# The last 528 columns of a hybrid decoder layer, cut in 512 and 16 instead of twice 264

## The edit

The last two units are 512 and 16 columns instead of 264 and 264, for the first projection, the GLU, the gates and the up projection of the last block. In the up projection each kind has two PSUM banks and two tiles of its own: banks 0 and 1 and rl for unit 0, banks 2 and 3 and 16 columns each of sgs for the 16 columns. The waits go by the same unit of two feature groups back, instead of two units back. The wait ahead of bank 3 in the down projection is now for the last relu.

```diff
-UNITS = [(0, 512), (512, 512), (1024, 512), (1536, 264), (1800, 264)]
+UNITS = [(0, 512), (512, 512), (1024, 512), (1536, 512), (2048, 16)]
 BLOCKS = [(0, 512), (512, 512), (1024, 512), (1536, 528)]
-BUNITS = [[(0, 512)], [(0, 512)], [(0, 512)], [(0, 264), (264, 264)]]
+BUNITS = [[(0, 512)], [(0, 512)], [(0, 512)], [(0, 512), (512, 16)]]
...
+    def up_out(mi, u):
+
+        if u:
+            return PS[2 + mi % 2], sgs[:, 16 * (mi % 2):16 * (mi % 2) + 16]
+        return PS[mi % 2], rl[mi % 2]
...
-                        tt(hid[:, mi, t0:t0 + n], rl[j % 2][:, 0:n], rl[j % 2][:, 0:n], ALU.mult)
+                        r = up_out(mi, u)[1]
+                        tt(hid[:, mi, t0:t0 + n], r[:, 0:n], r[:, 0:n], ALU.mult)
...
-                        if j >= 2:
-                            s.wait_ge(dve_done, at("dve", "hid", *prev[j - 2]))
-                        func(rl[j % 2][:, 0:n], PS[j % 2][:, 0:n], AF.Relu, bias=c_["b_up"][:, mi:mi + 1])
+                        if mi >= 2:
+                            s.wait_ge(dve_done, at("dve", "hid", bi, mi - 2, u))
+                        bank, r = up_out(mi, u)
+                        func(r[:, 0:n], bank[:, 0:n], AF.Relu, bias=c_["b_up"][:, mi:mi + 1])
...
-                            if j2 >= 2:
-                                t.wait_ge(act_done, at("act", "up", bi, *units[j2 - 2]))
-                            elif j2 == 0:
+                            if mi >= 2:
+                                t.wait_ge(act_done, at("act", "up", bi, mi - 2, u))
+                            elif mi == 0 and u == 0:
...
-                                j = mm(PS[j2 % 2][:, 0:n], w[k][0][:, ml * 128:ml * 128 + 128], x1T[:, k, t0:t0 + n], k == 0, k == 7)
+                                j = mm(up_out(mi, u)[0][:, 0:n], w[k][0][:, ml * 128:ml * 128 + 128], x1T[:, k, t0:t0 + n], k == 0, k == 7)
...
                         elif kg == 0 and c == 4:
-                            t.wait_ge(dve_done, at("dve", "pl", bi - 1, 1, 3))
+                            t.wait_ge(act_done, at("act", "up", *last_up))
```

More of the change, by code:

```diff
@@ L1122, in _ @@
                 join()
-                j = 0
                 todo = len(TILES[bi + 1]) if bi < 3 else 0
@@ L1129, in _ @@
                         now[0] = "side"
-                        tt(hid[:, mi, t0:t0 + n], rl[j % 2][:, 0:n], rl[j % 2][:, 0:n], ALU.mult)
+                        r = up_out(mi, u)[1]
+                        tt(hid[:, mi, t0:t0 + n], r[:, 0:n], r[:, 0:n], ALU.mult)
                         dve.mark("hid", bi, mi, u)
-                        j += 1
                     now[0] = "main"
@@ L1372, in _ @@
             for bi in range(4):
-                j = 0
-                prev = []
                 for mi in range(32):
@@ L1377, in _ @@
                         s.wait_ge(pe_done, at("pe", "up", bi, mi, u))
-                        prev.append((bi, mi, u))
-                        if j >= 2:
-                            s.wait_ge(dve_done, at("dve", "hid", *prev[j - 2]))
-                        func(rl[j % 2][:, 0:n], PS[j % 2][:, 0:n], AF.Relu, bias=c_["b_up"][:, mi:mi + 1])
+                        if mi >= 2:
+                            s.wait_ge(dve_done, at("dve", "hid", bi, mi - 2, u))
+                        bank, r = up_out(mi, u)
+                        func(r[:, 0:n], bank[:, 0:n], AF.Relu, bias=c_["b_up"][:, mi:mi + 1])
                         act.mark("up", bi, mi, u)
-                        j += 1
                 for _, behind in down_order(bi):
@@ L1719, in _ @@
             for bi in range(4):
-                units = [(mi, u) for mi in range(32) for u in range(len(BUNITS[bi]))]
-                j2 = 0
+                last_up = (bi, 31, len(BUNITS[bi]) - 1)
                 for cg in range(8):
@@ L1735, in _ @@
                                     t.wait_ge(w[k][1], w[k][2])
-                                if j2 == 0 and k % 2:
+                                if mi == 0 and u == 0 and k % 2:
                                     t.wait_ge(dve_done, at("dve", "x1T", bi, k))
-                                j = mm(PS[j2 % 2][:, 0:n], w[k][0][:, ml * 128:ml * 128 + 128], x1T[:, k, t0:t0 + n], k == 0, k == 7)
+                                j = mm(up_out(mi, u)[0][:, 0:n], w[k][0][:, ml * 128:ml * 128 + 128], x1T[:, k, t0:t0 + n], k == 0, k == 7)
                             done(j, "up", bi, mi, u)
-                            j2 += 1
                     pe.mark("group", gi - 1)
@@ L1761, in branch @@
                     elif n == 0:
-                        t.wait_ge(act_done, at("act", "up", bi, *units[-1]))
+                        t.wait_ge(act_done, at("act", "up", *last_up))
                     else:
```

## What the kernel has to compute

```python
z = x @ w_in + b_in
u_a, z_b, gate_a, gate_b = jnp.split(z, [...], axis=-1)
y_a = y * jax.nn.sigmoid(y @ w_glu + b_glu)          # y: GELU of the S5 scan's output
u_b, v_b = jnp.split(jax.nn.gelu(z_b), 2, axis=-1)
y_b = u_b * spatial_mix(layer_norm(v_b))
merged = sigmoid(gate_a) * (y_a @ w_branch_a) + sigmoid(gate_b) * (y_b @ w_branch_b)
x1 = layer_norm(DN_ALPHA * x + merged @ w_out + b_out)
ff = jnp.square(jax.nn.relu(x1 @ w_up + b_up)) @ w_down + b_down
ple = sigmoid(x1 @ w_ple_gate + b_ple_gate) * (p @ w_ple)
x2 = layer_norm(DN_ALPHA * x1 + ff + ple)
```

## The kernel as it stood

| | before |
|---|---|
| time, median of 2 runs | 1123.08 us (1120.48 to 1125.67) |
| the profiled execution: time, span | 1120.08 us, 1118.5 us |
| spans of the 8 cores | 1111.9 to 1118.5 us |
| granted TensorE clock, by core | 0.940 to 0.947 |
| busy: TensorE | 961.6 us (86%) |
| busy: VectorE | 711.2 us (64%) |
| busy: ScalarE | 289.9 us (26%) |
| chain that ended last: TensorE, VectorE, DMA | 72%, 11%, 6% |

### Profiler output for the unedited kernel

One profiled execution on the slowest core, in us unless ns is written; L12 is line 12 of the kernel. 1 busy time (PEld: TensorE's weight loads), 2 busy tenths in 40 slices (PEclk: granted clock), 3 DMA queues, 4 the chain that ended last, 5 costly groups with the idle time before them and its releaser, 6 DMA issues.

```text
span 1118.5 us, 17817 instructions; the slowest of 8 cores (1111.9 to 1118.5 us)
## 1 busy us (share of the span) xinstructions
PE 961.6 (86%) x5657; PEld 489.9 (44%) x5746; DVE 711.2 (64%) x1143; ACT 289.9 (26%) x440; POOL 125.3 (11%) x169
## 2 busy tenths in 40 slices
PE   1489937687679999877999999999998999999991
PEld 0145523354435444633444444444443445774440
DVE  7879986487245555834684486854776855840448
ACT  0254524344342212222200233001330002540000
POOL 9004530000000011000010020100101000100003
PEclk9789968899889999988999999999999999999996
DMA  9977998411753658178634469244593333563202
GB/s 154 155 91 76 114 112 100 73 28 30 103 97 46 162 57 95 28 166 202 189 108 120 102 172 272 75 118 110 134 258 101 114 109 91 183 194 105 85 30 78
DMA packets 98560, 129.64 MB, mean 116 GB/s; under 512 B 7011, under 2 KB 88803, under 8 KB 97958
## 3 DMA queue, kind: packets, MB, share of 16 engines
q1 hardware_dynamic: 79894, 91.71, 28.6%
q0 software_dynamic: 18576, 36.78, 26.6%
HBM read 154.38 MB, written 25.54 MB: 161 GB/s over the span
## 4 chain that ended last, share of the span: by engine, by line
PE 72%; DVE 11%; issue 6%; DMA 6%; ACT 2%; SPq 1%; DVEq 0%; POOL 0%; ACTq 0%; POOLq 0%
PE psa L1397 47%; PE psb L1397 23%; DMA ring<-sc_w_up 4%; DVE strm L581 1%; DVE dd L586 1%; DVE k L581 1%; ACT CAp L1189 1%; SPq L366 1%; DVE lst L606 1%; PE psa L1712 1%; DMA o_y<-strm 1%; DMA strm<-x_tok 1%; DVE dd L590 1%; PE psb L1432 1%; DVE strm L590 1%
## 5 line engine op out<-in xcount | busy, mean ns | idle before, releaser
L1397 PE MATMUL psa<-x1T,ring 128*128 128x512 bf16 (+1 forms) x1264 | 232.6, 342 | 12.9 <-DMA ring<-sc_w_up 11.1
L1397 PE MATMUL psb<-ring,hid 128*128 128x512 bf16 x1001 | 227.0, 379 | 1.4 <-issue 0.2
L1397 PEld LDWEIGHTS psa<-x1T,ring 128*128 128x128 bf16 x1280 | 121.8, 98 | 123.3 <-issue 27.4
L1397 PEld LDWEIGHTS psb<-ring,hid 128*128 128x128 bf16 x1024 | 99.2, 98 | 118.6 <-issue 1.7
L581 DVE TENSOR_TENSOR hid<-rl 128x512 bf16<-128x512 f32 (+1 forms) x160 | 94.0, 587 | 86.8 <-ACT rl L1192 84.8
L1192 ACT ACTIVATE rl<-psa,cst 128x512 f32<-128x512 f32 (+1 forms) x160 | 96.7, 604 | 152.7 <-PE psa L1397 146.7
L1192 ACT ACTIVATE pgt<-pgt 128x512 f32<-128x512 f32 (+1 forms) x34 | 21.4, 629 | 315.6 <-DVE pgt L581 315.6
L1192 ACT ACTIVATE sig<-psa,bhalf 128x512 f32<-128x512 f32 (+1 forms) x100 | 60.2, 604 | 143.6 <-PE psa L1397 136.9
L581 DVE TENSOR_TENSOR pgt<-psa,bpg 128x512 f32<-128x512 f32 (+1 forms) x34 | 23.5, 691 | 92.9 <-PE psa L1397 92.5
L1397 PE MATMUL psa<-xJ,Wub 128*128 128x512 bf16 (+1 forms) x158 | 38.8, 413 | 45.7 <-DMA xJ<-xT 32.2
L530 POOL TENSOR_SCALAR lrs<-lmv 128x1 f32<-128x1 f32 (+1 forms) x34 | 15.2, 447 | 454.3 <-DVE lmv L610 454.3
(11 more groups left out here) (196 smaller groups left out, 1175.0 us busy)
## 6 DMA issues: line engine op xcount, KB each, us to landing
ring<-sc_w_up SPq DMA_DIRECT2D x128, 256.0 KB, 5.3
ring<-sc_w_down SPq DMA_DIRECT2D x128, 256.0 KB, 4.2
sc_w_up<-w_up POOLq DMA_DIRECT2D x8, 1024.0 KB, 44.3
sc_w_down<-w_down POOLq DMA_DIRECT2D x16, 512.0 KB, 15.4
strm<-x_tok SPq DMA_DIRECT2D x16, 512.0 KB, 9.0
o_y<-strm SPq DMA_DIRECT2D x16, 512.0 KB, 5.7
xJ<-xT POOLq DMA_DIRECT2D x3, 1024.0 KB, 25.9
Wgb<-w_in POOLq DMA_DIRECT2D x2, 1024.0 KB, 31.4
```

The costliest lines, as they stand in the source:

```text
L1397: return t.matmul(out, lhsT=lhsT, rhs=rhs, start=start, stop=stop, **kw)
```

## On the chip

The edit cost 1.2% of the run time.

The changed kernel takes 1135.76 us (median of 11 runs), the one before 1121.02 us beside it (median of 10). The ratio is 1.0122 with a 95% interval of 1.0106 to 1.0138: slower by 1.2%, 13.7 us. In some executions of either kernel the cores of one die or of both ran slower at a lower granted clock, so the ratio is that of the means without them (the medians have them in), and further down, where too few others are left, no ratio is given and rows come from cores without it. 1128 us were predicted, with a range up to 1134.

The account below looks back on a forecast made before the run. TensorE was taken to bound the kernel where the pieces are used most. Up projection 1.9, other pairs 1.1, gaps 0.5 and gates' end 2 us summed to +5.5 us, giving 1128 us, range 1121 to 1134 us.

Parts of the forecast that it names:

- The up projection: Up projection of the last block: a 512 and 16 pair costs 241 ns, 7 more than before; 256 pairs, +1.9 us.
- The end of the gates: Gates' end: layer-norm steps and small operations fall behind the last large piece, ending near 479 instead of 473.84 us; +2 us counted.
- 2 us of the 5: Gates' end into block 0: weight ring loads start with TensorE's gate end, which moves less than VectorE's; +2 us counted.
- The remaining pairs: Gates, GLU and first projection: 240 pairs, some 150 on TensorE's path, +1.1 us; possible short gaps add +0.5 us.
- 0.5 us for gaps: 16-column pieces that wait and signal every 0.2 us may leave short gaps: +0.5 us.
- The way to the other side: Not slower: block 0 ring waits swallow the gates' delay, hidden 16-column matmuls save 4.6 us; 1119 us, no separate chance given.

## Afterwards

### Why the prediction was wrong

The kernel became 13.7 us slower where 5.5 were forecast. The direction was right, and so was that it stays within 2%; the size was not.

**The up projection: right.** It was priced at 241 ns for a pair of 512 and 16 columns against 233.6 for two of 264, 1.9 us in all. It measured 241.1 ns and 1.93 us, with this part of the change alone as well as with all of it. The kernel with this part alone was 0.29% slower (0.16 to 0.41%, or 1.8 to 4.6 us). Short and long pieces had banks of their own there, and no wait of TensorE appeared.

**The end of the gates: the mechanism was seen and the delay then cut down; this is the step that failed.** Meant are the gate units with m from 4 to 7, called the late gates here, beside which VectorE takes the steps of the first layer norm. The forecast had VectorE finish its last layer-norm step 5 us later, because the steps are handed out one per unit and four of them come behind TensorE's last long unit. Counted from the first w_out matmul it finished 6.5 us later (76.55 to 83.06 us on core 4). Then the forecast said that TensorE's end of the gates would move less and with it the loads of the weight ring, and counted 2 us of the 5. That reason fails. The runs show 6.5 us from the first w_out matmul to the first up matmul (82.2 to 88.8), and 6.4 of it already at the last gate matmul (73.0 to 79.4). Some 0.7 us of it are the price of 96 pairs of matmuls at 7.5 ns, which the forecast had elsewhere in its sum. TensorE can't finish early: in the gates a unit may run only two units ahead of the VectorE product that frees its bank, and two units of 16 columns are 0.6 us of work where two of 264 were 2.8 us. Its waits on gate products went from 0.7 to 5.0 us (core 4). The whole shift is handed on: block 0 takes 85.4 us to its down projection before and 85.1 after. Its waits on the weight ring swallow nothing, since the program issues those loads behind the last gate matmul: TensorE was idle for them 11.0 us before and 11.2 after (means of the cores). The 10.93 and 14.17 us that the forecast took for waits are transfers in the chain that ended last, and not idle time of TensorE.

**The main cause** is therefore the late gates: with 512 and 16 only in the units of m from 4 to 7 the kernel before became 0.73% slower (0.58 to 0.88%), 8.2 us, with 79.43 us from the first w_out matmul to the last gate matmul, as in the changed kernel. Inside it two things act together; what follows is the time from the first w_out to the first up matmul, as none of these changes is shown to move the kernel's time clear of the noise. With the layer-norm steps placed behind long units 3.9 of the 6.5 us came back. With each short piece directly behind its long neighbour 0.8 us came back, and with that order and four banks of their own for the short pieces 4.4, with no wait on a gate product left. So neither the short matmuls (25 ns each) nor the amount of VectorE's work (53.50 us busy there before, 53.52 after, core 4) is the cost. Nor is the granted clock, which fell from 1.00 to 0.50 by the end of the wait of 1.93 us: eight 16-column matmuls took 0.35 us ahead of the wait and 0.36 behind it. The cost is that units with almost no TensorE time share banks and a rule of one step per unit with units of 2.6 us.

**The remaining pairs: mis-sized.** For all pairs outside the up projection 1.1 us were counted, by the price of the matmuls, and 0.5 us for gaps. The GLU and the gates behind it lost 3.4 us. With 264 and 264 put back in the GLU alone they gave 3.5 us back on the same cores. In the GLU the last long piece leaves VectorE four products of 0.77 us behind it, TensorE has 0.24 us of short matmuls to cover them, waits 2.96 us before the first gate matmul (2.28 before), and the first gate unit runs at a granted clock of 0.50, its 8 matmuls in 3.57 us (core 4). The mean clock over the first 4 us of all cores was 0.86 before, 0.56 after. Three cores of the kernel before had that dip too (0.62 to 0.64). They took 69.2 us from there to the first w_out matmul and the other five 67.6 to 67.8. Of the 3.5 us that came back 1.4 lie ahead of the first gate matmul, and 2.2 behind it, where the matmuls were the same and the granted clock was not (1.00 on those four cores). The first 20 gate units, among the scan's work, lost 2.3 us; 1.2 came back with their cut put back, and the rest is not settled, with one profile of the kernel before to compare with.

**The way to the other side** that was named, with short matmuls hidden beside their neighbours and the delay swallowed by the ring's waits, did not happen in either half: the short ones cost 25.5 ns each and the delay passed through whole.

### What to carry to other kernels

A run-ahead of two units is worth the time of the units, not their number: before cutting a piece small, ask what TensorE has left to do while the neighbour's product and any side work of VectorE drain, and give the small pieces banks of their own or no side work. Here side work moved to long pieces gave back 3.9 of 6.5 us, and banks of their own, with each small piece behind its neighbour, 4.4. When the forecast finds a delay on one engine, follow it through the bank waits back to the other before discounting it. And a piece's price on TensorE can be right to a tenth of a microsecond, as here, and be the small part of the result.

### What the runs showed that was not expected

- A longer wait of TensorE by 0.7 us (2.28 to 2.96 us) went with a granted clock of 0.50 instead of 1.00 for the next 4 us on core 4, and where the wait was short and the clock high again, 2.2 us came back behind it, three times the 0.7. Three cores of the kernel before showed 0.62 to 0.64 after waits of 1.97 to 2.06 us, and the other five 1.00 after waits of 1.97 to 2.28 us, so the wait's length alone does not tell whether the clock falls. The late waits went with a lower clock in the transposes ahead of the up projection as well, 0.73 before and 0.50 after, though the stretch grew by 0.1 us only.
- A VectorE product of 16 columns takes 0.17 us against 0.69 for 512, and a tanh of ScalarE 0.27 to 0.28 against 0.69. The Trainium skill, page "VectorE: DVE Perf Modes", section "⚠️ The TRN2 errata — SBUF-src ops pay a fixed extra latency per instruction", states that (N+151)/0.96 ns holds for an fp32 tensor_tensor add of 512 and of 2048 elements. An estimate from that page's formula is 174 ns for 16 columns, and the squares of 16 columns here (fp32 in, bf16 out) took 175 to 176 ns.
